# A stream of weights held to two places in flight, not four

## What was changed

`window` gives 2 for every place instead of 4. SyncE then issues a place once the one two places ahead of it has landed. The list, the slots and every other wait are the same.

```diff
 def window(p):
 
-    return 4
+    return 2
```

## The computation

```python
mod = silu(c) @ w_ada + b_ada                      # 2048 x 12288
shift1, scale1, gate1, shift2, scale2, gate2 = jnp.split(mod, 6, axis=-1)
h = modulate(rms_norm(x, g_mix), shift1, scale1)
q, k, v, f_logit, u_g, v_g = parts(h @ w_in)       # 2048 x 5128
attn = forgetting_attention(rms_norm(q, g_q), rms_norm(k, g_k), v, f_logit + b_f)
sgu = chunked_spatial_gating(gelu(u_g), gelu(v_g), g_sgu, w_s, b_s)
x = x + gate1 * (concat(attn, sgu) @ w_out)        # 2048 x 2048
h2 = modulate(rms_norm(x, g_ffn), shift2, scale2)
x = x + gate2 * (square(relu(h2 @ w_ff1)) @ w_ff2) # 2048 x 8192, 8192 x 2048
```

## The kernel as it stood

| | |
|---|---|
| time, median of 3 runs | 777.76 us (776.6 to 777.88) |
| span of the profiled execution, slowest core | 777.4 us |
| spans of the 8 cores | 774.1 to 777.4 us |
| TensorE matmul, busy | 677.9 us (87%) |
| VectorE, busy | 641.5 us (83%) |
| ScalarE, busy | 440.1 us (57%) |
| moved by DMA | 258.10 MB, mean 332 GB/s |

### One profiled run, no edit

How to read it: one execution, slowest core, us unless ns; L and a number is a source line. 1 busy time by engine, 2 the same in 40 slices (tenths; PEclk the granted TensorE clock), 3 DMA queues, 4 the chain that set the end, 5 groups by cost and what they waited for, 6 DMA issues and landing times.

```text
span 777.4 us, 7962 instructions; the slowest of 8 cores (774.1 to 777.4 us)
## 1 busy us (share of the span) xinstructions
PE 677.9 (87%) x2808; PEld 529.7 (68%) x2808; DVE 641.5 (83%) x670; ACT 440.1 (57%) x615; POOL 33.7 (4%) x35
## 2 busy tenths in 40 slices
PE   4368786788699999988989978999999999898898
PEld 2356565665587788866767766888777777666676
DVE  1868879878988887866998798998889888788877
ACT  5722224256722353266767758887777767564665
POOL 1000000000000000010000000110101111000000
PEclk9789899999988888887899988999999999999999
DMA  8999999999999999999999999999999999999994
GB/s 263 340 340 337 332 346 343 341 337 328 349 340 342 329 343 340 343 326 322 337 341 342 331 338 339 345 347 331 334 345 344 339 331 346 331 343 342 343 333 157
DMA packets 36221, 258.10 MB, mean 332 GB/s; under 512 B 4043, under 2 KB 4555, under 8 KB 4949
## 3 DMA queue, kind: packets, MB, share of 16 engines
q1 hardware_dynamic: 35746, 256.41, 97.3%
q10 hardware_dynamic: 436, 1.19, 0.5%
HBM read 257.06 MB, written 0.52 MB: 331 GB/s over the span
## 4 chain that ended last, share of the span: by engine, by line
DMA 71%; DVE 17%; PE 7%; ACT 3%; issue 1%; SPq 0%; DVEq 0%; ACTq 0%
DMA raw<-in_stream 71%; DVE w_lo L848 8%; DVE raw L863 6%; PE bank L1201 1%; ACT w_hi L493 1%; PE bank L1203 1%; PE bank L1202 1%; PE bank L1231 1%; PE bank L1232 1%; PE bank L1224 1%; ACT xhat L512 1%; PE bank L1413 0%; DVE x_hat L1036 0%; SPq L409 0%; ACT h_hi L516 0%
## 5 line engine op out<-in xcount | busy, mean ns | idle before, releaser
L848 DVE TENSOR_TENSOR w_lo<-raw,w_hi 128x1024 fp32r<-128x1024 f32 x290 | 348.7, 1242 | 82.3 <-ACT w_hi L493 79.1
L493 ACT ACTIVATE w_hi<-raw 128x1024 fp32r<-128x1024 f32 x290 | 294.4, 1053 | 167.9 <-DMA raw<-in_stream 143.7
L1201 PE MATMUL bank<-w_hi,h_hi 128*128 128x512 f32 x608 | 258.2, 425 | 67.9 <-DVE w_lo L848 59.0
L1202 PE MATMUL bank<-w_hi,h_lo 128*128 128x512 f32 x608 | 250.1, 411 | 0.0
L1203 PE MATMUL bank<-w_lo,h_hi 128*128 128x512 f32 x608 | 249.9, 411 | 0.0
L863 DVE SCALAR_TENSOR_TENSOR raw<-raw,c_row 128x2048 f32<-128x2048 f32 x88 | 200.6, 2296 | 19.1 <-DMA raw<-in_stream 19.0
L1201 PEld LDWEIGHTS bank<-w_hi,h_hi 128*128 128x128 f32 x608 | 122.8, 202 | 110.9 <-DVE w_lo L848 67.3
L1203 PEld LDWEIGHTS bank<-w_lo,h_hi 128*128 128x128 f32 x608 | 122.6, 202 | 27.0
L1202 PEld LDWEIGHTS bank<-w_hi,h_lo 128*128 128x128 f32 x608 | 122.9, 202 | 23.3
L512 ACT ACTIVATE xhat<-xhat,mod,a 128x512 f32<-128x512 f32 x16 | 12.2, 809 | 77.1 <-DVE a L896 77.1
L1201 PE MATMUL bank<-w_hi,ff_hi 128*128 128x512 f32 x100 | 42.4, 424 | 12.2 <-DVE w_lo L848 12.1
(11 more groups left out here) (164 smaller groups left out, 542.6 us busy)
## 6 DMA issues: line engine op xcount, KB each, us to landing
raw<-in_stream SPq DMA_DIRECT2D x240, 1024.0 KB, 12.4
x_tok<-in_x SPq DMA_DIRECT2D x4, 1024.0 KB, 11.4
ws<-in_w_s_t ACTq DMA_DIRECT2D x1, 512.0 KB, 9.8
x<-in_x_own ACTq DMA_DIRECT2D x1, 512.0 KB, 14.9
out<-y SPq DMA_DIRECT2D x1, 256.0 KB, 2.0
out<-y SPq DMA_DIRECT2D x1, 128.0 KB, 1.8
out<-y ACTq DMA_DIRECT2D x1, 128.0 KB, 1.8
vecs<-in_vecs SPq DMA_DIRECT2D x1, 65.0 KB, 19.8
```

The costliest lines, as they stand in the source:

```text
L493: act.activation(w_hi[:, half % HALVES, :, :], raw[:, SLOT[s][hf], part:part + 2, :], ACT.Copy).then_inc(w_rounded, 1)
L848: dve.tensor_tensor(w_lo[:, SLOT[s][hf], part:part + 2, :], raw[:, SLOT[s][hf], part:part + 2, :], w_hi[:, half % HALVES, :, :].bitcast(F3 ...
L1201: pe.matmul(dst, lhsT=hi, rhs=wh, start=start, stop=False)
L1202: pe.matmul(dst, lhsT=lo, rhs=wh, start=False, stop=False)
```

## A guess before measuring

The prediction took the kernel to be bound by its DMA transfers from end to end. It summed 777.8 + 8 (first stage) + 5 (engine drift) to about 790 us, range 780 to 808.

## Measured

Change in run time: +12.3%.

With the window of two the kernel takes 873.83 us (median of 4 runs, 871.13 to 874.56), beside 777.82 us for the kernel before, measured with it: a ratio of 1.1229, interval 1.1213 to 1.1245, or 96 us more. The forecast of 790 us was far too low. The profiled execution has a span of 869.3 us (cores 852.4 to 869.3). All ratios and intervals here leave out executions in which a group of cores ran slower than the rest at a lower clock, while medians and ranges are over all executions, so a difference between two kernels is taken from the ratios.

The account below looks back on a forecast made before the run.

Parts of the forecast that it names:

- bound by its transfers from end to end: Whole kernel: DMA share nine tenths or more in nearly every slice, about 340 GB/s; idle DMA time adds to the end.
- the first stage loses for certain: First stage, behind four odd KV places that bring nothing: the queue empties, about 2 us each, in all 8 us.
- a transfer's fixed part: Every transfer: about 1.4 us, from a 128 KB store landing in 1.8 us, of which 0.4 are bytes.
- margin of 1.7 us: Steady stream: the next unit starts about 1.7 us before the queue is empty, so nothing is lost except by drift.
- the drift between the engines: Steady stream: 16 DMA engines drifting apart beyond 1.7 us cost 0.02 to 0.03 us a unit, about 5 us over 240.
- SyncE's waits for a slot: SyncE's issues: slot waits last at most 5.6 us, less than the 6.2 us later issue; they add and hide nothing.
- The way to a faster time: Whole stream: engines stay closer, two address streams, a unit takes 1.5% less, time near 774 us; chance of faster 0.05.

## Looking back

### Why the prediction was wrong

The main cause: with two units in flight, only one is queued when a landing is seen, and that is less than the stream needs to run on until the next unit's packets start. The DMA engines run dry just ahead of each new unit, in the whole stream, not only at four places. The number that shows it is the window of three, with nothing else changed: 788.27 us, with the DMA share of 200 to 700 us back at 1.00 and 338 GB/s, where the window of two had 0.92 and 302 GB/s and took 873.83 us. The times of the packets show where the idle time lies: on every core, averaged over all issues from 200 to 700 us, 1.8 to 3.7 of the 16 engines are without a packet 2.0 to 2.25 us after an issue, and at most 0.8 of them 3.0 us after it; with windows of three and four the average is 0.2 or less throughout.

Point by point:

- That the kernel is bound by its transfers from end to end, and idle DMA time is added to the end: right. The share was 1.00 before. The chain of waits that ended last was 71% DMA before and is 97% DMA after.
- That the first stage loses for certain, 8 us, because the window counts an empty place behind each odd KV place: right in mechanism, sized a little low for the slowest core. Its queue stood empty at the four places for 2.64 to 2.95 us each, 11.2 us in all; the mean of the 8 cores is about 9 us. Counting only places that bring a unit brought the time from 873.83 to 862.34 us, 11 us (14 by the ratios).
- That a transfer's fixed part is about 1.4 us, so that the next unit starts about 1.7 us before the queue is empty and nothing is lost in the steady stream: this is the step that failed. I took the fixed part from a small store of 128 KB that lands in 1.8 us. For a 1 MB load in the steady stream the packets start about 2.3 us after the issue, and with 0.3 us from the last packet to the report of the landing a restart takes about 2.6 us. And I let the left unit last 3.1 us, the mean; half of the 8 KB packets take 309 ns, so an engine whose packets all do is through its eight in 8 x 309 ns = 2.5 us. The margin of 1.7 us was in truth between 0.5 us and nothing.
- That the drift between the engines costs 0.02 to 0.03 us for a unit, about 5 us: mis-sized more than tenfold, and by the same error. The lag between the first and the last of the sixteen steps of a transfer's semaphore, which I take for the ends of the 16 engines' shares, was 5.5 us on the slowest core before the change and 1.6 us after it. 1.6 us would have fitted into a margin of 1.7; it doesn't fit into 0.5. The steady stream lost 0.34 us a unit, 66 us over 192 units. Beside the gaps, the first 48 MB lost about 14 us: with the empty places no longer counted they still landed that much later than with the window of four.
- That SyncE's waits for a slot neither add nor hide anything: right; the waits for TensorE fell from 31.9 to 9.9 us, and those for slots that VectorE held vanished.
- The way to a faster time (the engines stay closer together and a unit takes 1.5% less): its first half came true, 1.6 us of lag instead of 5.5, but it brought no speed. With the window of three the lag was 2.6 us and the steady rate the same 338 GB/s.

The other error is one of reading. The lag that the window of four had allowed stood in the trace before the change, in the sixteen steps of each semaphore: 5.5 us, nearly two units. I guessed it from the landings alone, which come every 3.1 us and show nothing of it. The three windows over whole units fit a rule of thumb for idle engines (slowest core): restart plus lag stays within what is left queued where no engine idles (four: 2.6 + 5.5 = 8.1 us of 9.3 us; three: 2.6 + 2.6 = 5.2 us of 6.2 us), and exceeds it where they do (two: 2.6 + 1.6 = 4.2 us of 3.1 us; three, two and one unit of 3.1 us are left). With each unit cut into two column halves and the window of two it fits as well (2.6 + 1.7 = 4.3 us of 4.7 us, DMA share 0.99), yet that kernel still took 871.3 us beside 812.4 us with the window of four: the rule tells of idle engines, not of the whole loss.

What a restart takes isn't one number. Behind an empty queue the first packet came 2.1 to 2.2 us after the issue on the slowest core, and 0.93 to 2.35 us over the 8 cores, in half of the cases under 1.2 us. Cores with 0.9 us there lose as much in the steady stream as the others (1.38 engines without a packet on core 1, 1.45 on core 0). Why the start differs between the cores, and between an empty queue and the steady stream, stays open.

On the fixed part the Trainium skill ("DMA: Bandwidth & Descriptors", section "Latency and other measured facts") gives a first-byte latency of about 600 ns for transfers issued from SyncE. The trace doesn't agree for this kernel: 0.93 us at the least, about 2.3 us in the steady stream. The same page of the Trainium skill (section "Anatomy of one DMA") fits a fixed cost of about 2.0 us, most of it completion, for transfers issued from GpSimd. Here the total is of that size, 2.6 us, but by the trace nearly all of it lies ahead of the first packet.

The steady loss has two parts. Of 0.35 us a unit (mean of the 8 cores), 0.27 are engines without a packet (1.37 of 16 on average, 0.16 before, each times the time of a unit) and 0.08 are packets that take longer (395 ns instead of 385). With each unit cut into two column halves, and the same cap of 2 MB with 1.5 MB left queued at a landing, the idle part fell to 0.04 us a MB and the packets' part was 0.13. Queueing more behind a landing takes the idle part away; the longer packets stay with the window of two. What makes them longer stays open: of the packets over 0.8 us on the slowest core 72% start 1.0 to 2.5 us after an issue (48% before), which is about where a new unit begins, but that they are part of the restart is argued from this, not shown, and fewer bytes in flight would explain them as well. An issue at the first of the sixteen steps, which would take away the lag and keep the restart, was not tried.

### What to carry to other kernels

A window on transfers in flight is to be judged by what is still queued when a landing is seen: that must outlast the restart, measured on a transfer of the same size in a loaded stream, plus the lag between the DMA engines. At 1 MB and 3.1 us a unit, two in flight cost 12%, three 1%, and the fourth bought only the last 7 us. A window must count transfers and not places of a list: four places that bring nothing emptied the queue four times, 11 us. Look at more than one core: behind an empty queue the same load started after 0.93 us on one and after 2.2 on another. And a DMA share of 1.00 with four in flight says nothing of how near the edge it is; the steps of the semaphores do.

### What the runs showed of the hardware that was not expected

- The start of a 1 MB load: about 2.3 us from issue to first packets in the steady stream, 0.93 to 2.35 us behind an empty queue, and about 1.4 us for the very first transfer of the program (issue at 0.81 us, packets from about 2.2 us). The first sixteen packets after an empty queue took 0.68 to 0.84 us at the median on the slowest core, instead of 0.31.
- Transfers of 64 partitions: each unit as two of them took the kernel from 873.8 to 1143.4 us, with all engines busy and 8 KB packets at 563 ns instead of 396. The Trainium skill ("DMA: Bandwidth & Descriptors", section "Rules for kernel authors") advises one 128-partition transfer over two for disjoint partition halves; this run agrees, and the price here was 30%. Why the packets take longer wasn't measured.
- Rows of 4 KB instead of 8 KB cost 4% (812.4 beside 781.3 us), with packets at a median of 159 and 309 ns, which is 3% for the same bytes.
- With two units in flight packets take longer on average, 395 ns instead of 385 for 8 KB, and with three they don't (385).
